# The first expert block of a decoder step: two low parts by GpSimd, first rows in halves, highs and index work moved forward

## The diff under test

The first two weight chunks have their highs written by ScalarE before it copies out the last rows, and their lows by GpSimd, ahead of its wait for the token list, and no longer by VectorE. The high buffers 0 to 2 change places, so that the first two do not lie where a factor of the last rows still does. The first block's rows are made in two halves (transposes, high part, low part), and the first up product waits for the first half alone. The destination and gate index work of VectorE moves from behind the first block's lows to ahead of its low rows.

```diff
-        o = h_at + N_H * CH
-        for i in range(HN):
-            whr[i], o = at(f"whr{i}", [P, 4 * FF], F32R, o)
+        whr_at = h_at + N_H * CH
+        o = whr_at + HN * CH
+        for i, j in enumerate((1, 2, 0, 3, 4, 5)):
+            whr[i], _ = at(f"whr{i}", [P, 4 * FF], F32R, whr_at + j * CH)
...
+        def weight_high(act, n):
+
+            act.wait_ge(m_ld[n % RN], 16 * (n // RN + 1))
+            if n >= HN:
+                act.wait_ge(m_c, n - HN + 1)
+            act.activation(whr[n % HN][:], wr[n % RN][:], ACT.Copy).then_inc(m_hi, 1)
...
+            for n in range(2):
+                pool.wait_ge(m_hi, n + 1)
+                pool.tensor_tensor(wl[n][:], wr[n][:], whr[n][:].bitcast(F32), ALU.subtract).then_inc(m_lo, 1)
             dense_done(pool)
...
-        def step_T(pe, b, s):
+        def step_T(pe, b, s, halves=False):
...
+                if halves and k == KF - 1:
+                    last.then_inc(half_T[0], 1)
...
-                if c == 0:
+                if b == 0 and c == 0:
+                    pe.wait_ge(half_xl[0], half_xl[1] + 1)
+                elif b == 0 and c == 1:
+                    pe.wait_ge(m_xl, 1)
+                if b and c == 0:
...
             act.wait_ge(h2_ok, PT + NH_D)
-            for n in range(3):
-                high(n)
+            high(2)
...
+            act.wait_ge(half_T[0], half_T[1] + 1)
+            act.activation(xTh[0][:, 0:KF, :], q[0][:, 0, :].rearrange("p (k t) -> p k t", t=P), ACT.Copy).then_inc(half_xT[0], 1)
             act.wait_ge(m_T, 1)
-            rows_T(0)
+            act.activation(xTh[0][:, KF:KD, :], q[0][:, 1, :].rearrange("p (k t) -> p k t", t=P), ACT.Copy).then_inc(m_xT, 1)
...
-            low(0)
-
...
+            table_rows_of()
+            dve.memset(gsf[:, 0:1], 1.0)
+            dve.drain()
+            gate_index(g2i[:, 0:NE], tok0[:], gsf[:, 0:NE], gsf[:, 1:NE + 1], NE).then_inc(gate_ok[0], 1)
+            dve.wait_ge(half_xT[0], half_xT[1] + 1)
+            tt(xTl[0][:, 0:KF, :], q[0][:, 0, :].rearrange("p (k t) -> p k t", t=P), xTh[0][:, 0:KF, :].bitcast(F32),
+               ALU.subtract).then_inc(half_xl[0], 1)
             dve.wait_ge(m_xT, 1)
-            rows_low(0)
-            low(1)
+            tt(xTl[0][:, KF:KD, :], q[0][:, 1, :].rearrange("p (k t) -> p k t", t=P), xTh[0][:, KF:KD, :].bitcast(F32),
+               ALU.subtract).then_inc(m_xl, 1)
+            dve.wait_ge(m_lo, 2)
+            low(2)
             dve.wait_ge(w_ready, 1)
...
-            low(2)
             low(3)
...
-                if b == 0:
-                    table_rows_of()
-                    dve.memset(gsf[:, 0:1], 1.0)
-                    dve.drain()
-                    gate_index(g2i[:, 0:NE], tok0[:], gsf[:, 0:NE], gsf[:, 1:NE + 1], NE).then_inc(gate_ok[0], 1)
-                elif b == 3:
+                if b == 3:
...
+            for n in range(2):
+                weight_high(act, n)
             for t, rows in tiles(1)[NH_D:]:
                 act.wait_ge(xc_ok, KD + 1 + t - NH_D + 1)
```

More of the change, by code:

```diff
@@ L600, in build @@
         base_in, late_out = (v_out, 16), (mc_in, 32)
+        half_T, half_xT, half_xl = (id_ok, 1), (csig_ok, 1), (sic_ok, 1)
         gate_ok, pair_ok, row_pr, same_ok, shared_pr, means_ok = (dst_ok, 2), (wk_ok, 4), (w_ready, 2), (xrow_ok, 2), (w_ready, 3), (rt_e, 1)
@@ L972, in T @@
                 pe.wait_ge(m_xg[b % 2], 16 * (b // 2 + 1))
-                step_T(pe, b, b % 2)
+                step_T(pe, b, b % 2, b == 0)
             def up(b, c):
                 n = up_no(b, c)
-                if c == 0:
+                if b == 0 and c == 0:
[3 more added lines that the diff above has]
+                if b and c == 0:
                     pe.wait_ge(m_xl, b + 1)
@@ L1087, in high @@
             def high(n):
[L1088 to L1093, removed]
+                if n < NCH - 2:
+                    weight_high(act, n)
             def square(i, n, row, rows, again=0):
```

## What the kernel has to compute

```python
h2 = rms_norm(x, norm2_g) * (1 + sc2) + sh2
g_logits = hf @ w_rg + b_rg
g_sel = jnp.argmax(g_logits, axis=-1)
e_logits = (hf @ w_re + b_re).reshape(t, N_GROUPS, EXPERTS_PER_GROUP)
top_v, top_i = lax.top_k(e_logits[tok, g_sel], TOP_K)
gate = jax.nn.softmax(top_v, axis=-1) * g_prob[tok, g_sel][:, None]
...
def expert_block(args):
    xb, e = args                       # 128 rows of one expert
    return (jax.nn.silu(xb @ w1[e]) * (xb @ w3[e])) @ w2[e]
...
x = x + g2 * y
```

## The kernel as it stood

| | |
|---|---|
| median of three runs | 1603.71 us (1603.6 to 1604.34) |
| the profiled execution | 1603.39 us, its span 1601.6 us |
| TensorE (PE) busy | 1553.2 us, 97% of the span |
| VectorE (DVE) busy | 1256.5 us, 78% |
| ScalarE (ACT) busy | 802.3 us, 50% |
| GpSimd (POOL) busy | 375.2 us, 23% |
| one low part of a chunk (VectorE, 196 times) | 2284 ns mean |
| one high part of a chunk (ScalarE, 196 times) | 1911 ns mean |
| granted TensorE clock over the span | 0.994 |

### Profiler output for the unedited kernel

How to read it: one execution, slowest core, us unless ns; L and a number is a source line. 1 busy time by engine, 2 the same in 40 slices (tenths; PEclk the granted TensorE clock), 3 DMA queues, 4 the chain that set the end, 5 groups by cost and what they waited for, 6 DMA issues and landing times.

```text
span 1601.6 us, 23289 instructions
## 1 busy us (share of the span) xinstructions
PE 1553.2 (97%) x9097; PEld 1332.6 (83%) x9097; DVE 1256.5 (78%) x1698; ACT 802.3 (50%) x878; POOL 375.2 (23%) x274
## 2 busy tenths in 40 slices
PE   6999999999999999999999998999999999999994
PEld 3777788878889999999999986788888888888882
DVE  4668887756747888886655458999999999999995
ACT  4222232335333222323233256788778877887773
POOL 2311000000000000002000201455665455445441
PEclk9999999999999999999999999999999999999997
DMA  9966222425334332233322767999999999999975
GB/s 338 317 196 195 83 80 86 149 76 154 120 91 156 109 92 80 70 91 99 115 79 87 233 225 263 344 399 380 402 393 378 376 377 373 401 380 387 396 261 221
DMA packets 219025, 362.48 MB, mean 226 GB/s; under 512 B 19806, under 2 KB 168382, under 8 KB 193562
## 3 DMA queue, kind: packets, MB, share of 16 engines
q1 hardware_dynamic: 196476, 323.10, 56.3%
q0 software_dynamic: 21792, 35.72, 7.7%
q10 hardware_dynamic: 646, 2.15, 0.3%
HBM read 363.16 MB, written 32.34 MB: 247 GB/s over the span
## 4 chain that ended last, share of the span: by engine, by line
PE 90%; DVE 6%; DMA 1%; DVEq 1%; issue 1%; ACT 1%; POOLq 0%; POOL 0%; SPq 0%
PE z L2932 16%; PE z L2934 16%; PE z L2933 16%; PE z L904 7%; PE z L902 7%; PE z L903 7%; PE z L919 4%; PE z L921 4%; PE z L920 4%; PE q L893 2%; PE q L2823 2%; PE q L2842 1%; DVE conv L2352 1%; DMA ada_h<-in_w_ada_dram 1%; DVE wl L1281 1%; PE q L910 1%
## 5 line engine op out<-in xcount | busy, mean ns | idle before, releaser
L1281 DVE TENSOR_TENSOR wl<-wr,whr 128x2048 fp32r<-128x2048 f32 x196 | 442.2, 2284 | 0.0
L2932 PE MATMUL z<-h_hi,w_hi 128*128 128x272 f32 (+1 forms) x1248 | 406.7, 326 | 2.3 <-DVE h_lo L2171 1.8
L2934 PE MATMUL z<-h_hi,w_lo 128*128 128x272 f32 (+1 forms) x1248 | 402.5, 322 | 0.0
L2933 PE MATMUL z<-h_lo,w_hi 128*128 128x272 f32 (+1 forms) x1248 | 401.3, 322 | 0.0
L1093 ACT ACTIVATE whr<-wr 128x2048 fp32r<-128x2048 f32 x196 | 371.1, 1911 | 54.8 <-PE z L904 53.9
L2171 DVE TENSOR_TENSOR w_lo<-w_raw,w_hi 128x1024 fp32r<-128x1024 f32 (+1 forms) x168 | 179.4, 1068 | 127.4 <-ACT w_hi L1870 127.4
L2932 PEld LDWEIGHTS z<-h_hi,w_hi 128*128 128x128 f32 x1248 | 234.7, 188 | 28.3 <-issue 7.3
L2934 PEld LDWEIGHTS z<-h_hi,w_lo 128*128 128x128 f32 x1248 | 234.4, 188 | 16.6
L2933 PEld LDWEIGHTS z<-h_lo,w_hi 128*128 128x128 f32 x1248 | 234.8, 188 | 15.6 <-issue 0.2
L902 PE MATMUL z<-whr,xTh 128*128 128x512 f32 x528 | 208.8, 396 | 0.4 <-DVE xTl L1281 0.4
L904 PE MATMUL z<-wl,xTh 128*128 128x512 f32 x528 | 206.1, 390 | 0.0
(11 more groups left out here) (480 smaller groups left out, 2301.8 us busy)
## 6 DMA issues: line engine op xcount, KB each, us to landing
wr<-in_w_dram SPq DMA_DIRECT2D x198, 1024.0 KB, 7.6
w_raw<-in_w_in_dram SPq DMA_DIRECT2D x104, 512.0 KB, 3.8
ada<-in_w_ada_dram SPq DMA_DIRECT2D x6, 2048.0 KB, 14.3
w_raw<-in_w_branch_dram SPq DMA_DIRECT2D x48, 256.0 KB, 2.8
w_raw<-in_w_out_dram SPq DMA_DIRECT2D x16, 512.0 KB, 3.9
ada_h<-in_w_ada_dram SPq DMA_DIRECT2D x2, 2048.0 KB, 15.4
ada_u<-in_w_ada_dram SPq DMA_DIRECT2D x2, 2048.0 KB, 9.9
ada_m<-in_w_ada_dram SPq DMA_DIRECT2D x2, 2048.0 KB, 10.7
```

What stands on the lines that cost most here:

```text
L1281: return dve.tensor_tensor(out, a, b, op)
L2932: pe.matmul(out, w_hi[w][:, k, :], hi[:, k, t0:t1], start=(k == 0), stop=False)
L2933: pe.matmul(out, w_hi[w][:, k, :], lo[:, k, t0:t1], start=False, stop=False)
L2934: last = pe.matmul(out, w_lo[w][:, k, :], hi[:, k, t0:t1], start=False, stop=(k == kn - 1))
```

## Forecast, written ahead of the run

TensorE was taken to bound the expert blocks, starting late and waiting twice for VectorE. A 2.8 us gain at the first down product, against GpSimd's cost and some 0.5 us of selection stretch, gave 1601.3 us, 2.4 less, range 1600.0 to 1605.0.

## Measured

Run time stayed within half a per cent, up by 0.2%.

The changed kernel takes 1606.89 us, the median of 19 runs (1606.32 to 1607.57), against 1603.67 us of before in 19 runs: a ratio of 1.002, with a 95% interval of 1.0014 to 1.0026. It is 3.2 us slower. The profiled execution has a span of 1605.4 us, against 1601.6.

The account below looks back on a forecast made before the run.

Parts of the forecast that it names:

- some 0.5 us: VectorE's selection of the experts: GpSimd's reads beside it may stretch it by some 0.5 us.
- the change took nothing from the selection and the start of the rows: Start of the rows: set by VectorE's selection, ending in the gather's issue at 977.29 us; the change takes nothing out.
- forecast gain of 2.4 us: Whole kernel: predicted 1601.3 us, 2.4 us less than before.
- GpSimd's cost per low part: GpSimd's low parts: 4.6 us each, four times a 512-wide operation's 1.14 us, estimated from a one-input form.
- near 974: GpSimd ahead of the gather: two low parts started at 964.6 end near 974, 3 us ahead of the gather.
- The two high parts that ScalarE now writes ahead: ScalarE ahead of the last rows' copy: its 4.0 us wait holds two highs of 1.91 us.
- the relief of VectorE in the first block: First block: with VectorE relieved, the down product starts at 1004.85 against 1007.62, 2.8 us that should last to the end.
- without a gap to the transpose of the hidden values: First block on TensorE: it reaches the hidden transpose without a gap, at 999.95 us against 1002.65.
- 0.5 were forecast: First up product on TensorE: gains only 0.5 us, since filler products last until about 985.3 us.
- The feared loss: Gather behind ordinary GpSimd work: stalls like an earlier transfer, 8.0 us behind an iota; kernel about 1608.9 us.

## Review

### Why the prediction was wrong

**The main cause.** The two subtractions on GpSimd, 4.57 us each, ran beside VectorE's selection of the experts, and VectorE's cast and the comparison behind it, the first elementwise operation there with two inputs, were each held until one of them ended: 2.93 us in place of 0.17 and 4.41 in place of 0.18. The selection took 18.93 us in place of 11.51, and the gather of the first rows, which TensorE's first transposes wait for, went out 7.44 us later (984.73 against 977.29). With these subtractions taken off GpSimd and a scaled copy by ScalarE in their place (which leaves out the true low parts), the kernel took 1599.14 us in place of 1606.89, and the selection 11.51 us again. With the lows back on VectorE and all else of the change kept it took 1601.46 us, 1.8 us less than the kernel before in the same runs (1603.29).

**The step that failed** is the price of the overlap between GpSimd and VectorE. The prediction saw that GpSimd's low parts would run beside the selection, but allowed only "some 0.5 us" for it, with no row behind the figure, and held that the change took nothing from the selection and the start of the rows. The runs showed a hold in place of a slight stretching: in the changed kernel each held instruction waited until the GpSimd instruction beside it had ended. The term was 7.4 us: 2.76 us in the cast, 4.23 in the comparison, 0.4 in a wait for TensorE. It turned the forecast gain of 2.4 us into a loss of 3.2.

**What was right.** GpSimd's cost per low part was put at 4.6 us, from a 512-wide operation of 1.14 us, and measured 4.57. That was in part luck: the figure was scaled from a one-input operation, and where GpSimd ran one input at this size, it took 5.4 us. The subtractions ended at 973.64 us, as foretold (near 974). The two high parts that ScalarE now writes ahead fitted into its wait: the copy of the last rows started at 966.66 us, against 966.65 before.

**The gain was real, and a little larger.** The prediction put the relief of VectorE in the first block at 2.8 us. From the start of the first transposes to the first down product the kernel before took 25.28 us, the changed one 22.01: 3.27 us. TensorE came without a gap to the transpose of the hidden values behind the first up products, as foretold; 0.67 us of the gain lie ahead of the first up product (0.5 were forecast) and 2.60 behind it. So 7.0 us lost ahead of the transposes less 3.27 us is 3.73 us, and the profiled spans differ by 3.8; the medians by 3.2.

**The feared loss did not come.** The strongest way to a slower end was named as a stall of some 8 us of the gather behind ordinary GpSimd work, as an earlier indirect transfer had shown. The gather issued 0.90 us after the token list was done (983.83 to 984.73), as before the change (0.89 us). By itself that does not settle it, since GpSimd had been done for 11.1 us and a stall could have passed in that time. With the subtractions cut into pieces GpSimd was done only 5.74 us ahead of the gather, and it still issued 0.90 us after the token list. The earlier transfer differed in one thing: the kernel drains GpSimd between the iota and that transfer, the trace has a record of 7.27 us for that drain, and there is no drain between the subtractions and the gather. That the drain is what was waited for there is a reading; no run took it out. So the kernel did come out slower, but by the overlap that the sum had priced at 0.5 us, and not by the way that was named for it.

**What exactly collides.** With GpSimd reading one input in place of two, the cast and the comparison lasted 3.78 and 3.64 us and the kernel took 1607.37 us: one input is enough. With each subtraction in eight pieces of 0.76 us no held instruction lasted over about 0.8 us, the selection 16.09 us and the kernel 1604.25 us: the hold is for one GpSimd instruction, but the next one holds again. The Trainium skill's page "SBUF — State Buffer" (section "Who interferes with whom") gives a rule of that kind, an exclusive hold by whichever instruction starts first; the traces of the changed kernel agree in the cast and the comparison. They do not agree everywhere: beside the one-input form the comparison ended 1.7 us before GpSimd's operation did, and beside the pieces a later cast was not held at all.

### What to carry to other kernels

A low share of busy time does not make GpSimd a free place: before moving elementwise work to it, list the VectorE instructions that run beside it, and count up to a full GpSimd instruction (here 4.6 us) for each cast or operation with two on-chip operands that falls into one, however few elements it has. Here not every such instruction was held, but the two that were cost 7.0 us. Give such work to GpSimd where VectorE is off the chain that ends last, and if that can't be had, try it in pieces: eight per subtraction gave back 2.8 of the selection's 7.4 us. Try the parts of a bundled change one by one: here early highs, halves and index work without the GpSimd part took 1601.46 us, 1.8 us less than before.

### What had not been expected of the hardware

VectorE's maxima and index searches ran beside GpSimd at full speed (0.44 us for the five maxima in both kernels), while a cast of five values and a two-input comparison of 20 were held for 2.76 and 4.23 us: in the changed kernel the kind of instruction, and not its size, went with being held, and what GpSimd had left to do set for how long. What sets the cast that was held apart from the later one that was not (0.16 us, beside the pieces) no run shows.

The waiting had a second, small cost, which the rows put down to TensorE's clock. It stood idle 8.4 us for the selection, and the granted clock fell from 1.00 to 0.50, that is from 2.4 to 1.2 GHz, and was back at 1.00 from 982 us. Windows of the changed kernel (stretch, its length, PE busy, granted clock, DMA share, GB/s):

```profile
966.00:969.00 3.00, 3.00 (x11) 1.00 1.00 306
969.00:973.00 4.00, 0.54 (x5) 0.83 0.98 309
973.00:976.00 3.00, 0.00 (x0) 0.50 0.54 221
976.00:978.00 2.00, 0.06 (x3) 0.50 0.01 4
978.00:980.00 2.00, 2.00 (x30) 0.50 0.00 0
980.00:982.00 2.00, 2.00 (x12) 0.54 0.03 8
982.00:984.00 2.00, 2.00 (x32) 1.00 0.00 0
```

From the difference of the best scores to the token list it took 7.33 us (976.50 to 983.83) against 6.89 before (969.51 to 976.40), where the clock was 1.00 throughout. VectorE waits 0.51 us in it for a product of TensorE (q<-ohv,ohr), and that product stands behind 14 filler products of no use, which took 3.17 us at the lower clock in place of 1.83 (the first line is of the kernel before, the others of the changed one):

```profile
971.93 1.83 PE L927 MATMUL z<-ident 128*128 128x128 f32 x14
```

```profile
979.00 3.17 PE L941 MATMUL z<-ident 128*128 128x128 f32 x14
...
982.01 0.79 PE L974 MATMUL q<-ohv,ohr 128*128 128x64 bf16 x18
```

The collision seems to go the other way round too. The record of the first gather on GpSimd lasts 2.33 us in the kernel before, beside a subtraction of VectorE (976.45 to 978.72), and the same with the lows back on VectorE, beside such a subtraction (976.11 to 978.38); in both it ends 0.90 us after the subtraction. Where VectorE runs no such subtraction beside it, it lasts about 1.0 us: 1.05 in the changed kernel, 1.02 with nothing on GpSimd. How much of that reaches TensorE is open. From the token list to the first transposes it is 5.94 us before, 5.98 with the lows on VectorE, 5.51 in the changed kernel and 4.82 with nothing on GpSimd, so that the last two differ by 0.7 us with records of the same length.

With one-input operations on GpSimd, VectorE's two-input operations ran freely from 973.0 us on, 1.7 us before GpSimd's record ended at 974.71, while an operation with constants on one input (subtract and multiply, 1.16 us in place of 0.18) lasted to 974.73. So the two kinds of VectorE instruction need not be held for the same length; the run does not say why. That GpSimd's one-input operation took longer (5.4 us) than the two-input one (4.57 us) stays unexplained too.
